# Products u and pooled of three slots inside the first attention slot, and projection transposes over several banks

## The chip, the cores and the metric

The kernel runs on all 8 NeuronCores of one Trainium2 chip, one program on all of them; no core talks to another. Each core has TensorE (PE), VectorE (DVE), ScalarE (ACT), GpSimd (POOL) and SyncE (SP), each with its own in-order queue; nearly all DMAs are issued from SP's queue. The metric is the time of one execution on the device, in microseconds of the slowest core, lower is better.

## The reference

One decoder block over x of 2 x 8192 x 1024. Only its first half is touched by the change:

```python
h = rmsnorm(x, norm1_g)
u, q, k, v, gl = split(h @ w_in)                  # 512 | 512 | 512 | 512 | 2048
mixed = ((trailing_mean(u, window_g) - u) @ pool_w) * pool_scale     # 4 groups, windows 2/4/8/16
ya = mixed @ w_branch_a
yb = differential_attention(qknorm(q), qknorm(k), v) @ w_branch_b    # 4 heads, causal, ALiBi
x = x + (sigmoid(gl_a + b) * ya + sigmoid(gl_b + b) * yb) @ w_out
x = x + relu(rmsnorm(x, norm2_g) @ w_ff1) ** 2 @ w_ff2
```

The trailing mean of a token block needs the 16 rows ahead of the block, the halo rows.

## The kernel before

Each core owns 2048 query rows of one sequence, as 16 blocks of 128 rows in 4 slots (3, 2, 1, 0; slot 3 holds the latest rows), and computes K and V of the whole sequence itself. A small recorder (`Prog.emit`, line 102) writes every instruction into its engine's queue in program order and derives the waits; all instructions therefore carry line 173. The order of the code is the order in each queue; nothing reorders it later.

**Projection (groups 0 to 15, line 615).** A group is 512 rows, computed by nine pieces (`proj_pieces`, line 427): v0 to v3 (8 products of 512 columns each, PSUM banks 5 and 6 in turn), k0 to k3 (8 products, banks 0 to 3) and q (32 products of 128 columns). K and Q are normed per head by `norm_tail`: a square on ACT, one product with a block of ones into bank 4 (`fin`, one piece later), Ln and Exp on ACT, one multiply on DVE. Between the pieces of group g the rows of group g+1 are normed (`norm_pieces`, line 373): `pa` loads 128 rows, squares and sums them on ACT and scales them on DVE; `pb` transposes the result with 8 products of 128 columns into one bank (`norm_B`) and lets DVE copy the bank out. `sched_AB` says after which piece each `pa` and `pb` stands. Line 403 picks the bank: 7, or from group 2 on 4 and 7 in turn. Groups 2 and 3 also carry one 128-row block of halo rows each, as a fifth `pa` and `pb`. Group 15 runs q first, then k, then v, with no rows to norm.

**Attention (640 tiles, line 1373).** Slots run 3, 2, 1, 0, four heads each; a head of slot s has 16(s+1) tiles, so slot 3 is tiles 0 to 255, slot 2 is 256 to 447, slot 1 448 to 575, slot 0 576 to 639. A full tile is 4 score products of 256 columns, one exponential of 1024 columns on ACT, and 8 products of 129 columns; the last 12 tiles of a head are smaller. Scores run two tiles ahead of the second products, in banks 0 to 3; banks 4 to 6 accumulate; bank 7 is left for other work. One tile per head (`emit_tri`) also needs a multiply on DVE.

**Background work.** After each tile, `pump` (line 1036) emits up to 1, 2, 3 or 4 products (slot 3, 2, 1, 0) from the queue `fq`, whose groups stand in a fixed order; a finished group must be read out of bank 7 before the next one starts. Groups are: halo (u of the halo rows, 4 x 8 products of 256 columns), u (u of a slot, 4 x 8 products of 512), pm (pooled times pool_w, 4 x 1), gate (16 x 8), br (16 x 4) and out (8 x 8). Each u group leaves a chain on DVE (copy, halo copy, 1 to 4 shifted adds, one subtract: list `dq`) that pm of that group needs. In slot 3 stand the halo groups and u and pm of slot 3 (`phase3`, tile 146); in `F4(s)` (line 1012), u and pm of slot s-1 stand between the out groups of slot s. `hooks` (function `at`) put other work at fixed tiles: `fold_load` and `fold_mul` scale w_u and the gate weights by norm1_g (load f32, multiply on DVE, write bf16 to DRAM as wub and wch; 10 parts of 1 MB in two buffers), `prep3` (tile 136) loads wub and h of slot 3 back. What is left in `fq` after tile 639 is emitted without a break by `drain_one` (line 1386): the tail. The first products of yb of a slot also wait for a tile (`nb`, 18 tiles after the slot's last one).

**MLP.** `p3b_comp` (line 1431) runs the two MLP products slot by slot; its last block writes 128 x 1024 f32 to `out` and ends the kernel.

Of the kernel before, what the change touches and what calls it, by code (L numbers as in the profile page):

```python
# [9 lines left out]
F32 = mybir.dt.float32  # L10
# [185 lines left out]
def build_nc():  # L196
# [35 lines left out]
    hsp = dbf("hsp", [NG * 128, 1024])  # L232

# [3 lines left out]
    with es:  # L237
# [4 lines left out]
                                     "lxr0", "lxr1", "lxr4", "lxr5", "lht0", "lwo0", "lwo1", "ldn0", "ldn1", "ldn2", "ldn3", "sx0", "sx1", "sx2", "sx3", "sx4", "sx5", "ldo0", "ldo1",  # L242
                                     "so0", "so1", "ld_g2", "ld_g1", "ld_sg"] + [f"lf{i}" for i in range(8)]
# [371 lines left out]
        for g in range(NG):  # L615
# [4 lines left out]
            if g > 1:  # L620
                tcount[0] = 0
# [59 lines left out]
        o_fs = [T0 + 16384, T0 + 24576]; o_fo = [T0 + 32768, T0 + 36864]  # L681
        fsv = [view(o, [2048], F32) for o in o_fs]; fov = [view(o, [2048], BF16) for o in o_fo]
        t_fs = [M.tok(o, 8192, "fs") for o in o_fs]; t_fo = [M.tok(o, 4096, "fo") for o in o_fo]
        t_wub = Tok("wub"); t_wch = [Tok(f"wch{i}") for i in range(8)]

        def fold_load(n):
            src = w_uc[:, n * 2048:(n + 1) * 2048] if n < 2 else w_gc[(n - 2) * 128:(n - 1) * 128, :]
            P.emit("sync", I("dma_start", out=fsv[n % 2], in_=src), writes=[t_fs[n % 2]], stream=f"fst{n % 2}")

        def fold_mul(n, q):  # L690
            k = n % 2
            nk = 4 if n < 2 else 8
            k0 = 4 * n if n < 2 else 0
            w_ = 2048 // nk
            step = nk // 4
# [918 lines left out]
```

How the kernel before makes its waits and increments, by code:

```python
        def run(eng):  # L159
            e = engobj[eng]
            for ins in self.q[eng]:
                for d in ins.waits:
                    e.wait_ge(sems[d.stream], val[id(d)])
                r = ins.fn(e)
                if ins.signal:
                    r.then_inc(sems[ins.stream], 16 if ins.stream not in ENGS else 1)
            for d in final_waits.get(eng, ()):
                e.wait_ge(sems[d.stream], val[id(d)])
```

## Time and profile before

| | us |
|---|---|
| median of 3 runs | 1648.64 |
| fastest and slowest of the 3 | 1645.39, 1814.97 |
| the profiled execution | 1644.89 |
| its span, slowest core (0) | 1643.3 |
| spans of the 8 cores | 1633.5 to 1643.3 |

| stretch of the span, us | what runs |
|---|---|
| 0 to 353 | projection |
| 353 to 609 | attention, slot 3 |
| 609 to 840 | slot 2 |
| 840 to 993 | slot 1 |
| 993 to 1064 | slot 0 |
| 1064 to about 1192 | tail |
| about 1192 to 1643 | MLP |

A row of the profile gives busy time of an engine and, after an arrow, what ended the idle time before it. PE counts as busy while a product is in its pipeline, so two queued products overlap and PE's share says little; the distance from one start to the next says more.

### The profile page before, as it was taken

To read this page: it belongs to the slowest core of one execution; us is meant where nothing else is said; L and a number is where in the kernel's file an instruction comes from. 1 tells how busy PE (TensorE), PEld (TensorE's weight loads), DVE (VectorE), ACT (ScalarE), POOL (GpSimd) and SP (SyncE) were. 2 spreads that over 40 slices of the span, in tenths; PEclk is the share of its full clock that TensorE was granted. 3 is DMA by queue.
4 is the path that set the end of the run, shared out by engine and by line. 5 is a ranking of instruction groups with operands and counts; after the bars stand their busy time and mean duration, and the time that the engine had idled before them with its cause. 6 is when DMAs were issued, how large, how long until landed. Compare 5 with 4: busy or idle time off the path is not lost.

```text
span 1643.3 us, 33020 instructions; the slowest of 8 cores (1633.5 to 1643.3 us)
## 1 busy us (share of the span) xinstructions
PE 1540.4 (94%) x11981; PEld 952.6 (58%) x12112; DVE 641.1 (39%) x1160; ACT 981.9 (60%) x1399; POOL 67.6 (4%) x109
## 2 busy tenths in 40 slices
PE   5889999999999989999999998889999999999999
PEld 2445555468778877777777776534444444444444
DVE  3555655541430421322433336645542151241321
ACT  5767777789998999888888887522131040230220
POOL 0000000000000000000100001101000000000000
PEclk9999999999999999999999999999999999999999
DMA  9446666328643412334452135365380211202002
GB/s 269 133 121 145 152 153 149 103 65 193 155 108 87 99 31 59 89 93 123 108 164 78 59 110 190 118 215 190 135 288 27 90 39 52 93 11 77 27 20 71
DMA packets 60799, 184.38 MB, mean 112 GB/s; under 512 B 22544, under 2 KB 23184, under 8 KB 56720
## 3 DMA queue, kind: packets, MB, share of 16 engines
q1 hardware_dynamic: 55808, 152.77, 29.6%
q0 software_dynamic: 4832, 29.50, 9.8%
q8 instruction: 100, 1.64, 0.4%
q14 instruction: 59, 0.48, 0.1%
HBM read 177.13 MB, written 47.32 MB: 137 GB/s over the span
## 4 chain that ended last, share of the span: by engine, by line
PE 72%; ACT 15%; issue 5%; DMA 4%; DVE 3%; ACTq 0%; DVEq 0%; SPq 0%
PE psum L173 72%; ACT arena L173 15%; DVE arena L173 3%; DMA arena<-xkv 2%; DMA arena<-wub 1%; DMA arena<-wch 0%; ACTq L163 0%; DMA wch<-arena 0%; DVEq L163 0%; SPq L173 0%; ACT L173 0%; SPq L163 0%
## 5 line engine op out<-in xcount | busy, mean ns | idle before, releaser
L173 PE MATMUL psum<-arena 128*128 128x512 bf16 (+3 forms) x11981 | 1540.4, 286 | 99.1 <-ACT arena L173 42.0
L173 PEld LDWEIGHTS psum<-arena 128*128 128x128 bf16 x12112 | 952.6, 98 | 686.4 <-issue 158.0
L173 ACT ACTIVATE arena<-psum,arena 128x1024 bf16<-128x1024 f32 (+4 forms) x709 | 637.5, 954 | 161.6 <-PE psum L173 149.5
L173 ACT ACTIVATE arena<-psum 128x512 bf16<-128x512 f32 (+1 forms) x292 | 166.6, 594 | 374.6 <-PE psum L173 346.7
L173 DVE SCALAR_TENSOR_TENSOR arena<-psum,arena 128x512 bf16<-128x512 f32 (+1 forms) x240 | 168.7, 709 | 242.6 <-ACT arena L173 163.4
L173 ACT ACTIVATE arena<-arena 128x1 f32<-128x1 f32 (+4 forms) x314 | 172.1, 562 | 65.9 <-DMA arena<-xkv 23.2
L173 DVE COPY arena<-psum 128x1024 bf16<-128x1024 bf16 (+5 forms) x162 | 97.5, 603 | 235.6 <-PE psum L173 233.9
L173 DVE TENSOR_TENSOR arena<-arena 128x512 bf16<-128x512 f32 (+7 forms) x213 | 143.8, 687 | 87.8 <-ACT arena L173 41.4
L173 DVE TENSOR_TENSOR arena<-psum,arena 128x512 f32<-128x512 f32 x32 | 22.1, 692 | 195.4 <-PE psum L173 195.4
L173 DVE SCALAR_TENSOR_TENSOR arena<-arena,psum 128x512 f32<-128x512 f32 x64 | 43.5, 686 | 130.8 <-PE psum L173 128.6
L173 DVE TENSOR_SCALAR arena<-arena 128x1024 bf16<-128x1024 f32 (+3 forms) x123 | 61.3, 501 | 45.2 <-ACT arena L173 39.2
L173 DVE SCALAR_TENSOR_TENSOR arena<-arena 128x128 f32<-128x128 f32 (+3 forms) x98 | 50.6, 517 | 16.7 <-POOL arena L173 9.6
L173 DVE CAST arena<-psum 128x512 bf16<-128x512 f32 x64 | 43.9, 687 | 11.7 <-PE psum L173 10.2
L173 POOL TENSOR_TENSOR arena<-arena 128x4 f32<-128x4 f32 (+1 forms) x32 | 26.3, 822 | 517.3 <-DVE arena L173 517.3
L173 POOL DMA_DIRECT2D w_b<-w x32 | 16.1, 504 | 405.6 <-ACT arena L173 405.3
L173 POOL DMA_DIRECT2D x1s<-arena x32 | 17.8, 556 | 199.2 <-DVE arena L173 186.5
L173 ACT ACTIVATION_READ_ACCUMULATOR arena<-arena 128x1 f32 x82 | 15.4, 188 | 0.0
L173 DVE TENSOR_SCALAR arena<-psum,arena 128x512 bf16<-128x512 f32 x11 | 8.2, 748 | 17.6 <-PE psum L173 17.5
L173 DVE COPY arena<-arena 64x512 bf16<-64x512 bf16 (+1 forms) x48 | 12.5, 260 | 6.5 <-ACT arena L173 3.8
L173 POOL DMA_DIRECT2D wob<-w_oc x4 | 3.4, 847 | 75.2 <-DVE arena L173 75.2
L173 POOL DMA_DIRECT2D wch<-w_abc x4 | 3.2, 791 | 79.6 <-DVE arena L173 79.6
L173 DVE DVE_READ_ACCUMULATOR arena<-arena 128x1 f32 x66 | 5.4, 83 | 0.0
(9 smaller groups left out, 10.6 us busy)
## 6 DMA issues: line engine op xcount, KB each, us to landing
arena<-xkv SPq DMA_DIRECT2D x64, 512.0 KB, 5.0
arena<-wch SPq DMA_DIRECT2D x32, 768.0 KB, 5.1
w_b<-w POOLq DMA_DIRECT2D x32, 512.0 KB, 5.7
arena<-w_b SPq DMA_DIRECT2D x32, 512.0 KB, 9.3
arena<-x1s SPq DMA_DIRECT2D x32, 512.0 KB, 4.4
arena<-w_gc SPq DMA_DIRECT2D x8, 1024.0 KB, 13.1
arena<-xkv SPq DMA_DIRECT2D x32, 256.0 KB, 5.1
x1s<-arena POOLq DMA_DIRECT2D x32, 256.0 KB, 3.5
```

Of the source, the lines that this page charges most:

```text
L173: return lambda e: getattr(e, name)(*a, **k)
```

## The change

1. **Banks of the transposes.** `pb` takes the bank from a running count n of transposed blocks: banks 0 to 3 for the four blocks of group 0, then 5 and 6 in turn (blocks 4 to 11), then 7, 4, 5, 6 in turn, and 7 for the halo blocks.
2. **Halo rows.** Their two `pa` and `pb` leave groups 2 and 3 and stand in group 15, `pa` after pieces 0 and 2, `pb` after 2 and 4.
3. **Fold.** 20 parts of 512 KB instead of 10 of 1 MB, with one buffer instead of two, at another place in SBUF.
4. **u and pooled.** `phase3` starts at tile 54 and holds halo, then u and pm of slot 2, slot 1 and slot 3. `mixed` of slots 2 and 1 is written to DRAM (`mxs`) after its last pm and read back ahead of the first out group of the slot before. `F4(3)` and `F4(2)` hold out groups alone, and two reloads of wub fall away.
5. **`pump`.** The last product of a u group waits while the chain of the group before is unfinished.
6. **Last block.** Its two halves are written to `out` by two DMAs, each after its own add.

```diff
                 def pb(dst=dst, t_dst=t_dst, st=st):
+                    n_ = tcount[0]
                     tcount[0] += 1
-                    norm_B(hbs[st["k"]], t_hb[st["k"]], dst, t_dst, 4 if late[0] and tcount[0] % 4 in (1, 3) else 7)
+                    bi = n_ if n_ < 4 else 5 + n_ % 2 if n_ < 12 else (7, 4, 5, 6)[n_ % 4] if n_ < 64 else 7
+                    norm_B(hbs[st["k"]], t_hb[st["k"]], dst, t_dst, bi)
...
-                if g == 2 or g == 3:
-                    NA = NA + [NH[g - 2]]; NB_ = NB_ + [NHB[g - 2]]
-                    sched_AB(A, NA, NB_, [0, 1, 2, 3, 5], [2, 3, 4, 5, 7])
-                else:
-                    sched_AB(A, NA, NB_, [2, 3, 4, 5] if g < 2 else [0, 1, 2, 3], [4, 5, 6, 7] if g < 2 else [2, 3, 4, 5])
+                sched_AB(A, NA, NB_, [2, 3, 4, 5] if g < 2 else [0, 1, 2, 3], [4, 5, 6, 7] if g < 2 else [2, 3, 4, 5])
             else:
-                A[1] = both(A[1], zero_qz)
-                A[2] = both(A[2], lambda: make_qz(0, 3, 0))
-                for a in A:
-                    a()
+                A[5] = both(A[5], zero_qz)
+                A[6] = both(A[6], lambda: make_qz(0, 3, 0))
+                sched_AB(A, NH, NHB, [0, 2], [2, 4])
...
-            seq += [("wu", 0, s), ("wo", 0, s), ("wo", 1, s)] if s > 1 else [("wu", 0, s)] if s > 0 else []
+            seq += [("wo", 0, s), ("wo", 1, s)] if s > 1 else [("wu", 0, s)] if s > 0 else []
...
+            if s > 1:
+                m0 = o[(0, 0)]["mms"][0]
+
+                def first_o():
+                    P.emit("sync", I("dma_start", out=view(o_mixed, [2048], BF16), in_=mxs[(s - 1) * 128:s * 128, :]), reads=[t_mxs[s - 1]],
+                           writes=[T["mixed"]], stream="mxi")
+                    m0()
+                o[(0, 0)]["mms"][0] = first_o
+                return [o[(hf, b)] for hf in range(2) for b in range(4)]
...
-                    if fq[0].get("chain") and (dq or tile_no[0] < dq_t[0] + 2):
+                    if len(fq[0]["mms"]) == 1 and (dq or tile_no[0] < dq_t[0] + 2):
                         return
...
+                if dq and g.get("chain") and cur_g[1] == len(g["mms"]) - 1:
+                    return
...
-        for n in range(10):
-            at(2 + 12 * n, lambda n=n: fold_load(n))
-            for q in range(4):
-                at(22 + 12 * n + q, lambda n=n, q=q: fold_mul(n, q))
+        for n in range(20):
+            t0 = 1 + 8 * n if n < 4 else 33 + 13 * (n - 4)
+            at(t0, lambda n=n: fold_load(n))
+            for q in range(2):
+                at(t0 + 6 + q, lambda n=n, q=q: fold_mul(n, q))
...
-        at(136, prep3)
-        at(200, half_gb)
+        at(3, load_small)
+        at(34, lambda: load_hT(2))
+        at(44, load_wu3)
+        at(120, half_gb)
...
         def phase3():
             fq.extend([grp_halo(g) for g in range(4)])
-            u = [grp_u(3, g, lambda: wu3, lambda: T["wu"]) for g in range(4)]
-            pm = [grp_pm(g) for g in range(4)]
-            fq.extend([u[0], u[1], pm[0], u[2], pm[1], u[3], pm[2], pm[3]])
-        at(146, phase3)
+            first = {}
+            for s, nxt in ((2, 1), (1, 3), (3, None)):
+
+                def more(nxt=nxt):
+                    if nxt:
+                        load_hT(nxt)
+                        first[nxt]["nb"] = tile_no[0] + 9
+                u = [grp_u(s, g, lambda: wu3, lambda: T["wu"], more if g == 3 else None) for g in range(4)]
+                first[s] = u[0]
+                pm = [grp_pm(g, (lambda s=s: spill_mixed(s)) if g == 3 and s < 3 else None) for g in range(4)]
+                fq.extend([u[0], u[1], pm[0], u[2], pm[1], u[3], pm[2], pm[3]])
+        at(54, phase3)
```

How the queues move, at the three places that matter. PE, end of the projection (group 15 and the first scores); 128x128 are q and the transposes, 128x512 are k, v and the norm products. Before:

```order
L173 MATMUL psum<-arena 128x128 x32
L173 MATMUL psum<-arena 128x512
L173 MATMUL psum<-arena 128x128 x32
L173 MATMUL psum<-arena 128x512 x70
L173 MATMUL psum<-arena 128x256 x12
```

After:

```order
L173 MATMUL psum<-arena 128x128 x32
L173 MATMUL psum<-arena 128x512 x19
L173 MATMUL psum<-arena 128x128 x8
L173 MATMUL psum<-arena 128x512 x18
L173 MATMUL psum<-arena 128x128 x8
L173 MATMUL psum<-arena 128x512 x33
L173 MATMUL psum<-arena 128x256 x12
```

Two sets of 8 transposes have come in, after k1 and after k3; in groups 2 and 3 the set that stood ahead of q (a row of x40, 8 + 32) is gone, and the row there is x32.

SP, start of attention (w_uc and w_gc are the f32 weights to be folded, wub and wch the folded ones, hsp the stored h). Before:

```order
L173 DMA arena<-w_uc 128x2048 x2
L173 DMA wub<-arena 128x2048
L173 DMA arena<-w_gc 128x2048
L173 DMA wub<-arena 128x2048
L173 DMA arena<-w_gc 128x2048
L173 DMA wch<-arena 128x2048
```

After:

```order
L173 DMA wub<-arena 128x1024
L173 DMA arena<-w_uc 128x1024
L173 DMA wub<-arena 128x1024
L173 DMA arena<-w_gc 128x1024
L173 DMA arena<-hsp 128x1024 x4
L173 DMA wch<-arena 128x1024
L173 DMA arena<-wub 128x4096
L173 DMA arena<-w_gc 128x1024
```

The reload of wub (128x4096), which the first background product needs, stood behind all ten parts and now stands behind five parts out of twenty, right behind the first write of wch.

DVE, third and fourth head of slot 2, where x of slot 2 is updated (psum,arena 128x512 is the read-out of an out group). Before:

```order
L173 SCALAR_TENSOR_TENSOR arena<-psum,arena 128x512 x2
L173 COPY arena<-psum 128x4x128
L173 COPY arena<-arena 128x4x16
L173 TENSOR_TENSOR arena<-arena 128x4x143
L173 TENSOR_TENSOR arena<-arena 128x4x141
L173 SCALAR_TENSOR_TENSOR arena<-arena 128x512
L173 TENSOR_SCALAR arena<-psum,arena 128x512
```

In slot 3, third head, after the change (TENSOR_TENSOR 128x512 is a fold multiply, RECIPROCAL belongs to the head that has just ended):

```order
L173 RECIPROCAL arena<-arena 128x8
L173 TENSOR_SCALAR arena<-arena 128x4
L173 TENSOR_TENSOR arena<-arena 128x512 x3
L173 COPY arena<-psum 128x4x128
L173 COPY arena<-arena 128x4x16
L173 COPY arena<-arena 64x4x128 x2
L173 TENSOR_TENSOR arena<-arena 128x512 x2
L173 TENSOR_TENSOR arena<-arena 128x4x143
```

The chain of a u group (copy, halo copy, adds) has left the out groups of slots 2 and 1 and stands between fold multiplies and the end of a head in slot 3.

## Rows read from the trace of the kernel before

**Rows 1.** The page's head: span of the slowest core and of all cores.
```profile
span 1643.3 us, 33020 instructions; the slowest of 8 cores (1633.5 to 1643.3 us)
```

**Rows 2.** Windows: us, busy (xcount) of PE, PEld, DVE, ACT, POOL, granted clock, DMA, GB/s.
```profile
353.00:609.00 256.00, 242.33 (x2862) 205.22 (x2864) 72.15 (x146) 243.43 (x257) 11.89 (x19) 0.99 0.49 110
609.00:840.00 231.00, 220.88 (x2309) 170.93 (x2325) 69.16 (x147) 197.49 (x210) 16.10 (x27) 1.00 0.39 94
1064.00:1190.00 126.00, 117.49 (x559) 53.66 (x571) 67.49 (x115) 30.72 (x48) 10.34 (x18) 1.00 0.54 183
```

**Rows 3.** ACT in slot 3, timeline: start, duration, xcount, [idle before]; the exponentials.
```profile
502.62 15.17 ACT L173 ACTIVATE arena<-psum,arena 128x1024 bf16<-128x1024 f32 x15 [0.80 <-PE psum L173]
570.80 9.86 ACT L173 ACTIVATE arena<-psum,arena 128x1024 bf16<-128x1024 f32 x9 [0.27 <-PE psum L173]
```

**Rows 4.** DVE timeline: first copy at the end of heads 1, 2 and 4.
```profile
410.46 0.56 DVE L173 COPY arena<-psum 128x387 f32<-128x387 f32 x1 [23.08 <-PE psum L173]
471.80 0.56 DVE L173 COPY arena<-psum 128x387 f32<-128x387 f32 x1 [17.64 <-PE psum L173]
604.57 0.56 DVE L173 COPY arena<-psum 128x387 f32<-128x387 f32 x1 [14.88 <-PE psum L173]
```

**Rows 5.** Waits of PE, 471 to 605 us (total, times, longest), then of ACT, 490 to 505.
```profile
PE psum L173 <- DMA arena<-wub: 2.5, 1, 2.5
PE psum L173 <- issue: 2.3, 1, 2.3
...
ACT arena L173 <- PE psum L173: 3.8, 2, 3.0
```

**Rows 6.** The chain of waits, after the tail: start, us, products merged.
```profile
1184.39 10.74 PE psum L173 x49
```

**Rows 7.** PE timeline, groups 0 to 3 and a later one: transposes after an idle time.
```profile
43.55 8.06 PE L173 MATMUL psum<-arena 128*128 128x128 bf16 x47 [1.55 <-DVE arena L173]
59.78 2.55 PE L173 MATMUL psum<-arena 128*128 128x128 bf16 x17 [1.28 <-DVE arena L173]
...
66.49 8.12 PE L173 MATMUL psum<-arena 128*128 128x128 bf16 x65 [0.84 <-DVE arena L173]
76.87 11.27 PE L173 MATMUL psum<-arena 128*128 128x128 bf16 x73 [2.26 <-ACT arena L173]
88.45 0.38 PE L173 MATMUL psum<-arena 128*128 128x512 bf16 x1 [0.32 <-ACT arena L173]
90.88 8.12 PE L173 MATMUL psum<-arena 128*128 128x128 bf16 x65 [2.05 <-ACT arena L173]
107.39 4.54 PE L173 MATMUL psum<-arena 128*128 128x512 bf16 x26 [0.80 <-ACT arena L173]
114.33 8.13 PE L173 MATMUL psum<-arena 128*128 128x128 bf16 x65 [2.41 <-ACT arena L173]
221.62 0.55 PE L173 MATMUL psum<-arena 128*128 128x128 bf16 x7 [0.64 <-ACT arena L173]
```

**Rows 8.** DVE and ACT around the transposes of group 0 and of group 7.
```profile
42.72 0.68 DVE L173 COPY arena<-psum 128x1024 bf16<-128x1024 bf16 x1
220.61 0.75 DVE L173 TENSOR_SCALAR arena<-arena 128x1024 bf16<-128x1024 f32 x1 [0.28 <-ACT arena L173]
```

**Rows 9.** DMA issues: xcount, KB each, median us to landing.
```profile
arena<-w_gc SPq DMA_DIRECT2D x8, 1024.0 KB, 13.1
arena<-w_uc SPq DMA_DIRECT2D x2, 1024.0 KB, 8.2
wub<-arena SPq DMA_DIRECT2D x2, 512.0 KB, 5.7
arena<-wub SPq DMA_DIRECT2D x4, 1024.0 KB, 5.1
out<-arena SPq DMA_DIRECT2D x16, 512.0 KB, 2.9
```

**Rows 10.** Waits of DVE in 353 to 471 us: total, times, longest.
```profile
DVE arena L173 <- DMA arena<-w_gc: 22.1, 4, 11.0
```

More of the change, by code:

```diff
@@ L679, in build_nc @@
         mhalf = small[:, 88:92]
[L681 to L683 removed]
+        o_fs = T0; o_fo = T0 + 67584
+        fsv = view(o_fs, [1024], F32)
+        fov = view(o_fo, [1024], BF16)
+        t_fs = M.tok(o_fs, 4096, "fs"); t_fo = M.tok(o_fo, 2048, "fo")
         t_wub = Tok("wub"); t_wch = [Tok(f"wch{i}") for i in range(8)]
@@ L686, in fold_load @@
         def fold_load(n):
-            src = w_uc[:, n * 2048:(n + 1) * 2048] if n < 2 else w_gc[(n - 2) * 128:(n - 1) * 128, :]
-            P.emit("sync", I("dma_start", out=fsv[n % 2], in_=src), writes=[t_fs[n % 2]], stream=f"fst{n % 2}")
+            m = n - 4
+            src = w_uc[:, n * 1024:(n + 1) * 1024] if n < 4 else w_gc[(m // 2) * 128:(m // 2 + 1) * 128, (m % 2) * 1024:(m % 2 + 1) * 1024]
+            P.emit("sync", I("dma_start", out=fsv, in_=src), writes=[t_fs], stream="fst0")
         def fold_mul(n, q):
-            k = n % 2
@@ L701, in fold_mul @@
-            if q == 3:
-                if n < 2:
-                    P.emit("sync", I("dma_start", out=wub[:, n * 2048:(n + 1) * 2048], in_=fov[k]), reads=[t_fo[k]], writes=[t_wub], stream=f"fwr{k}")
-                else:
-                    P.emit("sync", I("dma_start", out=wch[(n - 2) * 128:(n - 1) * 128, 0:2048], in_=fov[k]),
-                           reads=[t_fo[k]], writes=[t_wch[n - 2]], stream=f"fwr{k}")
+            m = n - 4
+            if n < 4:
+                step, w_, k0 = 1, 512, 2 * n + q
+            else:
+                step, w_, k0 = 2, 256, (m % 2) * 4 + 2 * q
@@ new lines, in fold_mul @@
+            gc = small[:, 28 + k0:28 + k0 + step].unsqueeze(2).broadcast_to([128, step, w_])
+            sl = slice(q * 512, (q + 1) * 512)
+            P.emit("dve", I("tensor_tensor", out=fov[:, sl].rearrange("p (k c) -> p k c", c=w_),
+                            in0=fsv[:, sl].rearrange("p (k c) -> p k c", c=w_), in1=gc, op=ALU.mult),
+                   reads=[t_fs, t_g1c], writes=[t_fo])
+            if q == 1:
+                if n < 4:
+                    P.emit("sync", I("dma_start", out=wub[:, n * 1024:(n + 1) * 1024], in_=fov), reads=[t_fo], writes=[t_wub], stream="fwr0")
+                else:
+                    P.emit("sync", I("dma_start", out=wch[(m // 2) * 128:(m // 2 + 1) * 128, (m % 2) * 1024:(m % 2 + 1) * 1024], in_=fov),
+                           reads=[t_fo], writes=[t_wch[m // 2]], stream="fwr0")
@@ L872, in flush_dq, with grp_pm @@
                     dq_t[0] = tile_no[0]
-        def grp_pm(g):
+        def grp_pm(g, after=None):
             st = {}
@@ L890, in fin @@
                            reads=[tb[st["b"]], t_small], writes=[t])
+                if after:
+                    after()
             g_ = G([f], fin)
@@ L1469, in piece @@
                                reads=[tb[bi]], writes=[t_ost[k]])
+                        if s == 0 and blk == 3:
+                            finals[2 + half] = P.emit("sync", I("dma_start", out=out[r0:r0 + 128, half * 512:(half + 1) * 512],
+                                                                in_=ost[k][:, half * 512:(half + 1) * 512]), reads=[t_ost[k]], stream=f"so{2 + half}")
+                    if s == 0 and blk == 3:
+                        return
                     finals[k] = P.emit("sync", I("dma_start", out=out[r0:r0 + 128, :], in_=ost[k]),
@@ L1495, in build_nc @@
                     a()
-        run = P.finalize(nc, sems, {"sync": [finals[0], finals[1]]})
+        run = P.finalize(nc, sems, {"sync": [finals[i] for i in range(4)]})
         @block.sync
```

30 lines of the change are left out of this document (13 added, 17 removed).

## The prediction

> **What bounds the kernel now.** The page's head comes first: 1643.3 us of span on the slowest core [rows 1], 1644.9 for the whole execution, so 1.6 us lie around the span. Then the windows by stage: in slot 3 ACT is busy 243.4 of 256 us, in slot 2 only 197.5 of 231, in the tail 30.7 of 126 [rows 2]. The reader is to see that ACT sets the pace in slot 3 and PE everywhere behind it. PE's own busy time can't show this, so the timeline is read for distances. In the tail and the MLP 49 products of 512 columns take 10.74 us [rows 6]: less the last one's 0.38 us that is 10.36/48 = 0.216 us from one to the next. In slot 3, 15 exponentials in a row take 15.17 us, 1.01 us a tile, where the background is idle or runs halo products; 9 in a row take 9.86 us, 1.10 us a tile, where one u product goes into each tile [rows 3]. So a tile of slot 3 has room for about 0.13 of the 0.22 us of a u product. The change takes work from where each product costs 0.216 us to where it costs part of that; the sum is about that difference.
>
> **Where the products go.** Counted in the order of both programs, the 1200 background products stand so: slot 3 73 before and 140 now, slot 2 286 and 292, slot 1 217 and 187, slot 0 83 and 105, tail 541 and 476. The tail loses 65.
>
> **Tail: -14.0.** Nothing runs beside PE there that could take over (ACT 31 of 126 us), and 541 x 0.216 = 117 of its roughly 126 us are products. 65 x 0.216 = 14.0 us. Bounds: 12 if one of the stalls at group ends comes back, 16 if the eleven groups that go take their share of the other 9 us with them.
>
> **Slot 3, more u and pm: +8.2.** The price comes from the heads in which it was paid. From the end of head 1 to the end of head 2 is 471.80 - 410.46 = 61.34 us without background; heads 3 and 4 together take 604.57 - 471.80 = 132.77 us, 10.1 more than 2 x 61.34 [rows 4]. Of these, 3.8 us are ACT's two waits behind the wait for wub at the first halo product, and 2.3 a wait of PE for nothing the profile shows [rows 5]. The remaining 4.0 to 4.1 us are one slot's 32 u and 4 pm products (32 halo products, at 1.01 us a tile, are free). Two more slots: +8.2. The tile rates give the same: 8 x 0.085 us and a gap of 0.27 us per u group [rows 3] is 0.95, times 8 groups 7.6, with 8 pm products. Bounds: 5 (more of them in small tiles at head ends) and 13 (each u and pm product at nearly its full 0.216).
>
> **Slot 3, DVE: +1.** Before, folds ended at tile 125, ahead of all background work; now fold multiplies, u chains and head ends share DVE's queue. DVE waited 22.1 us for w_gc in the first two heads [rows 10], and nobody minded. Now a late w_gc holds up the read-out of bank 7, behind which the next u group stands on PE, and once per head the mask multiply, behind which the tile stands. The parts are half as long and 13 tiles (13 us) apart, and 1 MB takes 13.1 us [rows 9], so such a wait should be rare. I take 1 us; 0 to 5.
>
> **Slot 3, the wait for wub: -2.8.** Before it cost ACT 3.8 us [rows 5]. Now wub is needed at tile 54, 353 + 54 x 1.01 = 407.5 us, and behind it stand five parts in one buffer, each a load, two multiplies and the write's issue, then a write's landing and the load of 1 MB. The first load can start when group 15 has read wv, at 352.5. Half-size parts are not in the trace: 1 MB takes 8.2 (w_uc) or 13.1 us (w_gc, while two overlap with writes), a 512 KB write 5.7 [rows 9], so I take 5.5 for a half load and 7.5 for a turn: 352.5 + 5 x 7.5 = 390, + 5.7 + 5.1 = 401, six us early. Bounds: turns of 6, 393, no wait; turns of 10, 413, 6 us and more. I take 1 us, a gain of 2.8; bounds -3.8 and +4. The Trainium skill (DMA: Bandwidth & Descriptors, "Anatomy of one DMA") speaks against cutting transfers: each pays about 2.0 us whatever its size, plus bytes at 436 GB/s. By that rule, as an estimate, 1 MB takes 4.4 us and a half 3.2, which would cost 20 us of DMA time over the stream of 20 parts but land wub near 385, no wait, and make the sum 1 us better; the trace's 8.2 and 13.1 are two to three times as long.
>
> **Slots 2 to 0: +1.5.** 586 background products before, 584 now, at 0.216 each: nothing. But the order fits worse: the first head of slot 1 now runs out of work that may start (yb of slot 2 waits 18 tiles), has 20 products instead of 49, and 24 of its 32 tiles none. There a full tile runs at ACT's 1.01 us while PE needs about 0.88 (4 x 0.108 + 8 x 0.056), so some 12 extra tiles x 0.13 = 1.5 us of PE are lost. Bounds -3 (the chains no longer delay read-outs there) and +4. Reading `mixed` back hides behind 7 more out groups (64 x 0.216 = 13.8 us); unhidden it would cost some 5 us.
>
> **Halo rows out of groups 2 and 3: -6.5.** In group 3 PE stands 0.80 us ahead of a norm product and 2.41 ahead of the halo transposes, in group 2 0.32 and 2.05 [rows 7]; the halo transposes need bank 4 right behind the norm product whose result ACT has yet to read. That is 5.6 us, and 16 transposes at 0.055 (seven take 0.55 us, the last 0.22 of it) are 0.9. A later group has one such wait, 0.64 us [rows 7]. The 2.26 at 76.87 belongs to the lambda computation and stays. Bounds -7.5, -5. **Into group 15: +2.2.** 0.9 for the transposes, and for each of the two sets a wait for its scaled rows like the 0.64 of a later group [rows 7], since ACT has the norms of q and k in a row there: 1.3. Bounds 0.9 and 4.
>
> **Banks: -2.** From group 4 on nothing: the 0.64 us wait ends 0.26 us after the scale of the rows themselves (220.61 + 0.75) [rows 7, 8], whatever the bank. In groups 0 and 1 transposes do wait for the copy out of bank 7: 1.55 in group 0; three in group 1, the first 1.28 and the last 0.84, 2.9 together [rows 7]. Of group 0's little comes through: the new banks 5 and 6 are those of v0 and v1, and v0 must then wait for the copy that ends at 43.40 [rows 8], against a start at 43.99. Group 1 keeps about 2, since ACT is the slower there. Bounds -4, 0.
>
> **End: -0.2.** The last write is 256 KB behind the last add instead of 512; 512 KB land in 2.9 us [rows 9]. Bounds -0.6, 0. The `pump` rule and the earlier loads of small tables lie beside slot 3's ACT and cost nothing by themselves.
>
> **Sum.** -14.0 + 8.2 + 1 - 2.8 + 1.5 - 6.5 + 2.2 - 2 - 0.2 = -12.6. From 1644.9 that is 1632.3. The median of the runs shown is 3.7 us above the profiled execution, the fastest 0.5.
>
> **Rivals.** (a) Slot 3 pays in full: each of the 72 products 0.216 us and each of the 16 new read-outs its 0.27 gap, 15.6 + 4.3 = 19.9 instead of 9.2, and the sum is -2: 1643. For it: the tile has room for only 0.13 us; against: heads 3 and 4 paid 4.1 for 36. (b) Slower than before: wub comes late. Turns as long as w_gc's 13.1 us plus 1.8 for multiplies and issue: 352.5 + 74.5 + 10.8 = 438, 30 us behind tile 54, and PE stands there with scores behind it: 1632.3 + 29 = 1661. It decides from turns of 11.5 us on, where the stall reaches 13.5 us and eats the sum. For it: DVE's 11 us wait for one w_gc part [rows 10]; against: those were full parts, two in flight. (c) More is hidden: u at the lower bound (-3), all of the start-up waits (-2), the tail with its stalls (-2), no wub wait and no DVE delay (-2): (-9 together) -21.6, 1623. (d) The change does not do what it says: group 15 stalls as groups 2 and 3 did, so the halo move gives nothing (+4.3): 1637, inside the forecast's own range.
>
> **Chances.** Forecast with (d) 0.62 (own range 1624 to 1640), (a) 0.17, (c) 0.14, (b) 0.07. Range 1618 to 1646: it holds the forecast, (c) and most of (a) and leaves out (b). Two per cent, about what a measurement of this kernel can tell from no change, is 33 us. Faster by more needs (c) and most other bounds at once: 0.05; slower by more needs (b) at its worst: 0.03; within: 0.92.
>
> **What would show it.** The tail shorter by 14 us with the same 0.216 spacing; slot 3's heads 2 to 4 at 63 to 66 us each where head 1 stays at 61.3; no PE wait on wub over 2 us at tile 54; groups 2 and 3 without a wait of over 1 us ahead of q; a wait of about 1.4 us in group 15. A slot 3 longer by 20 us, or a wait of PE on DVE or on wub of several us, makes the prediction wrong.

## The result and the profile after

The changed kernel takes 1634.8 us (median of 5 runs, 1633.25 to 1639.94), the kernel before 1647.0 in the same session. The ratio is 0.9941, 95% interval 0.9927 to 0.9955, which is 9.7 us of 1647.0 and inside two per cent; the medians lie 12.2 us apart. The forecast was 12.6 us less, 1632.3, and 1634.8 is 2.5 above it. The profiled execution took 1633.25 us.

The page's head; it answers to [rows 1]:

```profile
span 1631.7 us, 33211 instructions; the slowest of 8 cores (1622.2 to 1631.7 us)
```

The slowest core is another one now (5 instead of 0), and one core can have a stall that its neighbours don't have. So stages are compared below as means over the 8 cores; a stage begins where ACT's timeline shows the first exponential of its first tile, and all numbers are of the profiled executions.

| stage | before | after | change | forecast |
|---|---|---|---|---|
| projection, to the first exponential | 353.5 | 349.7 | -3.8 | -6.3 |
| slot 3 | 251.8 | 263.4 | +11.6 | +6.4 |
| slots 2, 1, 0 | 454.5 | 449.6 | -4.9 | +1.5 |
| tail and MLP | 579.9 | 565.3 | -14.6 | -14.2 |
| span, mean core | 1639.7 | 1628.0 | -11.7 | -12.6 |

The sum came out, but three of its four lines did not: the projection and slot 3 gave 2.5 and 5 us less than forecast, and slots 2 to 0 gave 6 us that were not forecast at all. (In one profile below, that of the projection part alone, two cores of one die were disturbed by 18 us; its means leave them out.)

Windows of core 5, slot 3, slot 2 and the first 126 us of the tail, as in [rows 2]: us, busy (xcount) of PE, PEld, DVE, ACT, POOL, granted clock, DMA share, GB/s.

```profile
352.00:618.00 266.00, 251.95 (x2936) 211.94 (x2936) 101.22 (x197) 249.96 (x257) 11.11 (x19) 0.99 0.53 126
618.00:850.00 232.00, 221.14 (x2323) 169.73 (x2321) 56.06 (x128) 198.76 (x213) 16.63 (x28) 1.00 0.44 108
1067.00:1193.00 126.00, 118.91 (x580) 54.51 (x581) 69.80 (x121) 31.59 (x51) 12.49 (x22) 1.00 0.59 195
```

Where slot 3 had 72 us of DVE in [rows 2], it has 101 now, and slot 2 has 56 instead of 69: the chains have moved. PE's timeline in groups 0 to 3 of core 5, as in [rows 7]:

```profile
43.52 9.31 PE L173 MATMUL psum<-arena 128*128 128x512 bf16 x39 [1.42 <-DVE arena L173]
65.50 8.34 PE L173 MATMUL psum<-arena 128*128 128x512 bf16 x67 [0.78 <-ACT arena L173]
76.01 19.00 PE L173 MATMUL psum<-arena 128*128 128x128 bf16 x133 [2.17 <-DVE arena L173]
98.10 14.12 PE L173 MATMUL psum<-arena 128*128 128x128 bf16 x106 [0.21 <-ACT arena L173]
```

The waits of 2.05 and 2.41 us ahead of q are gone, as forecast; the one of the lambda computation (2.26 before, 2.17 here) stays. What it cost to put the halo blocks elsewhere stands in group 15. PE and DVE of core 5 there (TENSOR_SCALAR 128x1024 scales the halo rows, the MEMSETs zero Qz, CAST reads out a bank of v):

```profile
332.87 0.74 DVE L173 TENSOR_SCALAR arena<-arena 128x1024 bf16<-128x1024 f32 x1
333.76 6.17 PE L173 MATMUL psum<-arena 128*128 128x128 bf16 x26 [1.93 <-DVE arena L173]
340.58 0.74 DVE L173 TENSOR_SCALAR arena<-arena 128x1024 bf16<-128x1024 f32 x1
341.47 6.00 PE L173 MATMUL psum<-arena 128*128 128x128 bf16 x33 [1.54 <-DVE arena L173]
346.57 0.91 DVE L173 MEMSET arena<- 128x1024 bf16 x1 [0.16 <-issue]
347.65 0.91 DVE L173 MEMSET arena<- 128x1024 bf16 x1 [0.16 <-DVE arena L173]
348.48 0.63 DVE L173 CAST arena<-psum 128x512 bf16<-128x512 f32 x1
349.25 2.00 PE L173 MATMUL psum<-arena 128*128 128x512 bf16 x9 [1.78 <-DVE arena L173]
```

Three waits, 5.25 us together. All eight cores have them; with smaller ones, PE's waits in groups 14 and 15 are 6.7 us on the mean core, where the kernel before has 0.64. On core 5 the first is dearer than its 1.93: the window 330 to 340 shows

```profile
330.00:340.00 10.00, 7.22 (x31) 3.00 (x28) 2.94 (x5) 6.87 (x16) 0.00 (x0) 0.83 0.00 1
```

that is, a granted clock of 0.83. A third of these 10 us ran at 1.2 GHz, which is 1.7 us lost on top of the wait. Cores 2, 4 and 7 have the same 0.83 there, the other four 1.00 behind the same wait.

In slot 3, two places stand out in the lengths of the tiles. The first is the third tile of head 4 (tile 194), 1.5 to 2.0 us too long on every core. DVE, PE and ACT of core 1 (COPY 128x512 is the read-out of a u group, 128x387 that of an accumulator at the end of a head):

```profile
539.99 0.69 DVE L173 COPY arena<-psum 128x512 f32<-128x512 f32 x1 [4.11 <-PE psum L173]
540.78 0.20 DVE L173 COPY arena<-arena 128x64 f32<-128x64 f32 x1
541.08 1.60 DVE L173 TENSOR_TENSOR arena<-arena 128x572 f32<-128x572 f32 x2
542.60 1.75 DVE L173 COPY arena<-psum 128x387 f32<-128x387 f32 x3
543.30 0.33 PE L173 MATMUL psum<-arena 128*128 128x129 bf16 x3 [0.59 <-DVE arena L173]
545.37 2.12 ACT L173 ACTIVATE arena<-psum,arena 128x1024 bf16<-128x1024 f32 x2 [1.39 <-PE psum L173]
```

The accumulators could be read only after the halo copy and two adds of a u chain. The second place is tile 201, where cores 0, 2, 5 and 6 lose 2 to 6 us and the others 0.5 us or less. SP, DVE, PE and ACT of core 5:

```profile
538.74 0.32 SPq L173 DMA_DIRECT2D wch<-arena  x1
542.77 1.74 SPq L173 DMA_DIRECT2D arena<-hsp  x4
544.60 0.38 SPq L173 DMA_DIRECT2D arena<-w_gc  x1
...
555.75 1.90 DVE L173 TENSOR_TENSOR arena<-arena 128x512 bf16<-128x512 f32 x3 [5.52 <-DMA arena<-w_gc]
558.77 0.75 DVE L173 TENSOR_SCALAR arena<-psum,arena 128x512 bf16<-128x512 f32 x1
559.66 3.54 PE L173 MATMUL psum<-arena 128*128 128x512 bf16 x22 [5.05 <-DVE arena L173]
561.25 1.12 ACT L173 ACTIVATE arena<-psum,arena 128x1024 bf16<-128x1024 f32 x1 [5.82 <-PE psum L173]
```

The buffer was free for the next gate part once the write issued at 538.74 had landed, but the load was issued at 544.60, behind the loads of h, and landed 11 us later. The order is the same on every core: where this load took 6.0 to 6.5 us (cores 1, 3, 4, 7) nothing stalls, where it took 8.4 to 11.0 (cores 0, 2, 5, 6) the tile does. DVE stood at the fold multiply, the read-out of bank 7 behind it, PE at bank 7, ACT at the scores behind that.

DMA issues of after, as in [rows 9]: count, KB each, median us to landing.

```profile
arena<-w_gc SPq DMA_DIRECT2D x16, 512.0 KB, 5.6
arena<-w_uc SPq DMA_DIRECT2D x4, 512.0 KB, 5.0
arena<-wub SPq DMA_DIRECT2D x2, 1024.0 KB, 6.2
out<-arena SPq DMA_DIRECT2D x2, 256.0 KB, 2.0
```

### The profile page after: what moved, and what is told of

The parts are those of the page before. It is cut to its first block, busy times and chain, and to the rows that moved or that the text cites. A ratio compares the mean times of both kernels' runs of the same rounds, so it can differ in the third digit from the quotient of the medians.

```text
span 1631.7 us, 33211 instructions; the slowest of 8 cores (1622.2 to 1631.7 us)
## 1 busy us (share of the span) xinstructions
PE 1543.4 (95%) x12112; PEld 952.2 (58%) x12112; DVE 639.8 (39%) x1161; ACT 989.5 (61%) x1398; POOL 66.7 (4%) x109
## 4 chain that ended last, share of the span: by engine, by line
PE 77%; ACT 9%; DMA 6%; issue 4%; DVE 4%; SPq 0%; ACTq 0%; DVEq 0%; POOL 0%; POOLq 0%
PE psum L173 77%; ACT arena L173 9%; DVE arena L173 4%; DMA arena<-w_gc 2%; DMA arena<-xkv 1%; DMA arena<-wch 1%; DMA arena<-w_uc 1%; DMA wch<-arena 1%; DMA arena<-wub 0%; SPq L173 0%; ACTq L163 0%; DVEq L163 0%; POOL arena L173 0%; SPq L163 0%; POOLq L163 0%
## 5 line engine op out<-in xcount | busy, mean ns | idle before, releaser
L173 PE MATMUL psum<-arena 128*128 128x129 bf16 (+3 forms) x12112 | 1543.4, 287 | 84.9 <-DVE arena L173 49.8
L173 DVE TENSOR_TENSOR arena<-arena 128x512 bf16<-128x512 f32 (+6 forms) x213 | 142.8, 687 | 106.9 <-DMA arena<-w_gc 36.1
L173 DVE TENSOR_TENSOR arena<-psum,arena 128x512 f32<-128x512 f32 x32 | 22.1, 692 | 196.0 <-PE psum L173 196.0
L173 DVE TENSOR_SCALAR arena<-arena 128x1024 bf16<-128x1024 f32 (+4 forms) x123 | 61.3, 501 | 39.2 <-ACT arena L173 33.5
L173 DVE CAST arena<-psum 128x512 bf16<-128x512 f32 x64 | 43.9, 686 | 13.2 <-PE psum L173 11.7
L173 DVE COPY arena<-arena 64x512 bf16<-64x512 bf16 (+1 forms) x48 | 12.1, 255 | 7.5 <-ACT arena L173 4.6
```

Of the source, the lines that this page charges most:

```text
L173: return lambda e: getattr(e, name)(*a, **k)
```

## The experiments

Every ratio is to the kernel before, on the same chip.

### The two parts apart

`e_proj` is the kernel before with items 1 and 2 of the change, `e_attn` the changed kernel without them.

```diff
-                    norm_B(hbs[st["k"]], t_hb[st["k"]], dst, t_dst, 4 if late[0] and tcount[0] % 4 in (1, 3) else 7)
+                    bi = n_ if n_ < 4 else 5 + n_ % 2 if n_ < 12 else (7, 4, 5, 6)[n_ % 4] if n_ < 64 else 7
+                    norm_B(hbs[st["k"]], t_hb[st["k"]], dst, t_dst, bi)
...
-                if g == 2 or g == 3:
...
+                A[5] = both(A[5], zero_qz)
+                A[6] = both(A[6], lambda: make_qz(0, 3, 0))
+                sched_AB(A, NH, NHB, [0, 2], [2, 4])
```

(`e_proj` applies these hunks to the kernel before, `e_attn` takes them back in the changed one.)

> The kernel before with the projection part alone: new banks of the transposes, halo blocks in group 15, zeroing and first copy of Qz after pieces 5 and 6. Theory (the two parts are independent and the projection gave only 3.8 us in the two traces, mean over the cores): the first exponential 3.8 us earlier, everything behind it as before, time 4 us lower than before, ratio 0.9975. The prediction's terms (-6.5 + 2.2 - 2): 6.3 us lower, 0.996. Rival, the halo move gives nothing and only the start-up banks count: 2 us lower, 0.999.

> The changed kernel with the old projection (old banks, halo blocks in groups 2 and 3). Theory: first exponential as in the kernel before (353.5 us on the mean core), slot 3 longer by 11.6, slots 2 to 0 shorter by 4.9, tail shorter by 14.6: 8 us lower than before, ratio 0.995. The prediction's terms (-14 + 8.2 + 1 - 2.8 + 1.5 - 0.2): 6.3 us lower, 0.996. Rival, the parts interact (the late halo rows or the moved zeroing make slot 3 worse): more than 10 us lower, 0.994 or less.

Measured: `e_proj` 0.9978 (0.9962 to 0.9994), first exponential at 350.3, rest as before. `e_attn` 0.9954 (0.9940 to 0.9968): first exponential 352.9, slot 3 263.3, slots 2 to 0 450.5, tail and MLP 565.4. The stages show that the parts don't touch each other: what one does to its stages it does with and without the other. By the ratios they are -3.6 and -7.6 us of 1646.4, and the whole change -9.7, each to about 2.5. The projection gives about 3.5, not 6.3.

### Was it bank 4?

The prediction put the waits of [rows 7] ahead of the halo transposes on bank 4, which the norm product still held. So the halo blocks go back to groups 2 and 3, on bank 7, which the norm products don't use.

```diff
+                    if own != "halo":
+                        tcount[0] += 1
+                    bi = 7 if own == "halo" else n_ if n_ < 4 else 5 + n_ % 2 if n_ < 12 else (7, 4, 5, 6)[n_ % 4]
...
+                if g == 2 or g == 3:
+                    NA = NA + [NH[g - 2]]; NB_ = NB_ + [NHB[g - 2]]
+                    sched_AB(A, NA, NB_, [0, 1, 2, 3, 5], [2, 3, 4, 5, 7])
...
-                A[5] = both(A[5], zero_qz)
+                A[1] = both(A[1], zero_qz)
```

> The changed kernel with the halo blocks back in groups 2 and 3, but on bank 7, and zeroing of Qz after piece 1 of group 15 as before. Theory (in the kernel before the waits of 2.05 and 2.41 us were the conflict of two uses of bank 4, and group 15 pays 8.5 us for the halo blocks and for the zeroing behind its norms): groups 2 and 3 at about 22 and 20.5 us, group 15 as before, first exponential 6 us earlier than in the changed kernel (about 343.5 on the mean core), time 6 us lower than the changed kernel, ratio to before 0.989 to 0.990. Rival, a fifth block of rows in a group costs 2 us or more whatever its bank (ACT has five norms of rows besides q and k): groups 2 and 3 at 23 to 24 us, and the time 2 to 3 us lower than the changed kernel, 0.992.

Measured: 0.9956 (0.9931 to 0.9982); groups 2 and 3 take 24.6 and 23.8 us (before 25.6 and 24.0, after 21.5 and 19.8), groups 14 and 15 37.6 (before 37.6, after 46.1), and the first exponential comes at 349.4 as in the changed kernel. The theory fell: with a free bank the wait is still there, and the two groups together are only 1.2 us shorter than before. DVE and PE of core 0, group 3:

```profile
107.49 0.75 DVE L173 SCALAR_TENSOR_TENSOR arena<-psum,arena 128x512 bf16<-128x512 f32 x1 [2.04 <-ACT arena L173]
108.16 0.74 DVE L173 TENSOR_SCALAR arena<-arena 128x1024 bf16<-128x1024 f32 x1
109.05 4.20 PE L173 MATMUL psum<-arena 128*128 128x128 bf16 x41 [1.93 <-DVE arena L173]
```

The scale of the halo rows stands on DVE behind the multiply of a k norm, which waits 2.04 us for ACT; PE starts 0.15 us after the scale ends. It is the picture of group 15. So the new theory was: not the bank, but the rows, which come too late wherever their norm stands among the norms of q and k. It says that more distance between norm and transposes takes the wait away. The edit against `e_halo23`:

```diff
-                    sched_AB(A, NA, NB_, [0, 1, 2, 3, 5], [2, 3, 4, 5, 7])
+                    sched_AB(A, NA, NB_, [0, 1, 2, 3, 4], [2, 3, 4, 5, 8])
```

> As the run with the halo blocks back in groups 2 and 3 on bank 7, but their norm starts one piece earlier (after piece 4) and their transposes stand at the end of the group, behind q (after piece 8). Theory now (not the bank: the scaled rows stand on DVE behind the multiplies of the k norm, 1.94 us later than PE wants them; with four pieces between norm and transposes they are long ready): groups 2 and 3 about 3 us shorter each than in that run (21.6 and 20.3 us), group 15 as in the kernel before (37.6 us), first exponential near 343 on the mean core of an undisturbed die, 6 us earlier than in the changed kernel; time near 1628, ratio 0.989 to 0.990. Rival, the fifth block costs ACT its 2 us and ACT sets the pace of these groups: 23 to 24 us each, ratio as that run or 0.993.

Measured: 1626.5 us, 0.9881 (0.9863 to 0.9898). First exponential at 343.0, 10.5 us ahead of before; groups 2 and 3 take 22.6 and 20.6, groups 14 and 15 37.5. PE of core 4, group 3, where the halo transposes stand inside the first row, between q and the v pieces of group 4:

```profile
106.61 10.43 PE L173 MATMUL psum<-arena 128*128 128x512 bf16 x76 [0.56 <-ACT arena L173]
117.43 19.00 PE L173 MATMUL psum<-arena 128*128 128x128 bf16 x133 [0.38 <-DVE arena L173]
```

No stop ahead of them. The theory holds: the same two blocks cost about 7 us in groups 2 and 3 with two pieces between norm and transposes, and about 2 us with four (22.6 + 20.6 against 21.5 + 19.8 without them). The rival (ACT sets the pace, 23 to 24 us each) falls as a price, though not without a trace: of the 2 us that are left 0.9 are the transposes, and in group 2 seven of the eight cores have a new wait of 0.5 to 1.5 us for ACT ahead of a norm product.

### The zeroing of Qz

```diff
-                P.emit("dve", I("memset", Qz[k], 0.0), writes=[t_Qz[k]])
+                P.emit("pool", I("memset", Qz[k], 0.0), writes=[t_Qz[k]])
```

> The changed kernel with the two zeroings of Qz on POOL instead of DVE. Theory (a v piece of group 15 waits 1.94 us for a read-out that stands behind two zeroings of 0.91 us each on DVE): first exponential 1.9 us earlier, time 1.9 us lower than the changed kernel, ratio to before 0.993. Rival, the wait only moves to another read-out or to ACT: 0.5 us or nothing, 0.994.

Measured: 0.9940 (0.9918 to 0.9962), which can't tell 1.9 us from nothing. The trace can: the wait of 1.78 us is gone from every core, and groups 14 and 15 take 44.7 instead of 46.1 on the mean core.

### Slot 3: products, folds, head ends

First the price of the 72 products, by leaving them out (`e_no21`):

```diff
-                o[(0, 0)]["mms"][0] = first_o
...
-        at(34, lambda: load_hT(2))
+        at(34, lambda: load_hT(3))
...
-            for s, nxt in ((2, 1), (1, 3), (3, None)):
+            for s, nxt in ((3, None),):
```

> The changed kernel without u and pooled of slots 2 and 1 (left out: 64 u and 8 pm products, 8 chains, the writes and the reads of mixed; the branch products of slots 2 and 1 then use slot 3's mixed). It measures what the 72 products cost in slot 3, all in all. Prediction's price (8.2 plus 1 for DVE): slot 3 at 263.4 - 9.2 = 254 us on the mean core. Theory (1 to 1.1 us for each group of 8 plus 1.5 us at tile 194 and on the mean core 2.5 us at tile 201): 263.4 - 12.5 = 251. Rival, each product pays its full 0.216 us and each read-out 0.27 (19.9): 243.5, which is below four heads without background (4 x 61.3 = 245).

Measured: slot 3 249.9 on the mean core, heads of 61.1, 64.8, 62.3 and 61.8; the theory's 251 is nearer than the prediction's 254, and the rival's 243.5 falls. Next, the loads of the fold (`e_fold`):

```diff
-            at(t0, lambda n=n: fold_load(n))
+            if n == 0:
+                at(t0, lambda n=n: fold_load(n))
             for q in range(2):
                 at(t0 + 6 + q, lambda n=n, q=q: fold_mul(n, q))
+            if n < 19:
+                at(t0 + 7, lambda n=n: fold_load(n + 1))
```

> The changed kernel, but each part of the fold is loaded right behind the write of the part before it, 6 tiles earlier for the gate parts and ahead of the loads of h. Theory (slot 3's spread of 259.7 to 269.4 us over the cores is one late gate part at tile 201, for which the fold multiply keeps DVE while bank 7 and the mask multiply wait behind it): on every core slot 3 at 259 to 261, PE's waits for DVE in slot 3 at the 2.5 to 2.8 us that the good cores have, slowest core 4 to 5 us lower, ratio 0.991. Rival, the loads take longer whenever they are issued, because of contention: some cores still wait 3 us or more, ratio 0.994.

Measured: slot 3 259.6 to 262.7 on the 8 cores, 260.3 on the mean, where the changed kernel had 259.7 to 269.4. PE's waits in slot 3 (total, times, longest) on core 5, first of after, then of this run:

```profile
PE psum L173 <- DVE arena L173: 7.8, 10, 5.0
```

```profile
PE psum L173 <- DVE arena L173: 3.5, 8, 1.0
```

The stall is gone on every core. Yet the ratio is 0.9938 (0.9918 to 0.9958): the tail is 2.4 us longer (118.8 against 116.4 to the MLP's first read-out), and there PE's waits for wch are 3.4 us on the mean core instead of 2.2 (4.5 at once on core 0), and the lower clock costs 1.9 us instead of 0.9. Neither expectation had that: slot 3 went as the theory said, the time as the rival did.

The two runs and the two kernels split slot 3: 251.8 before; 249.9 without the products of two slots (-1.9, wub and an earlier start of slot 3's own); 260.3 with them (+10.4); 263.4 with late fold parts (+3.1). Of the 3.1, 1.9 lie in head 4, where tile 201 is, and 0.8 in head 1, where cores 0 and 6 wait for wub in after and not in `e_fold`: the terms wub and fold don't separate cleanly. Last, the ends of heads (`e_fin1`):

```diff
         def lazy_step():
             turn[0] += 1
-            if dq and (turn[0] % 2 or not fnq):
+            if dq and any(0 <= e - tile_no[0] - 1 < 3 for e in ends):
+                pass
+            elif dq and (turn[0] % 2 or not fnq):
                 flush_dq(1)
```

> The changed kernel, but no step of a u chain is put on DVE in the last three tiles of a head. Theory (at the end of head 3 the copies of the accumulators stand behind halo copy and two adds of the chain, 1.5 to 2 us on every core): tile 194 at the length of the other first tiles of a head, slot 3 shorter by 1.5 to 2 us on every core, ratio 0.993. Rival, the wait is for bank 7's read-out or the chain comes back at the next pm: less than 0.5 us.

Measured: 0.9934 (0.9913 to 0.9956). Tile 194 has its normal length, but slot 3 is only 0.8 us shorter (262.6), since a fold part is late on more cores (at tile 205 on five of them now, where PE waits 3.8 to 5.3 us for DVE), and slot 1 is 0.6 longer, with 184 products of 512 columns in it instead of 180. Inconclusive for the time; for the place it shows what stood there.

### Why slots 2 to 0 became shorter

```diff
-                while k < POOL_W[g]:
+                while k < (POOL_W[g] if s == 3 else 1):
```

> The kernel before without the shifted adds of the u chains of slots 2, 1 and 0 (left out: 10 adds a slot on DVE; pooled is then taken from u itself). Theory (slots 1 and 0 became 7.0 us shorter by the change, 224.2 to 217.2, because the chains no longer hold up the read-outs on DVE there): slots 1 and 0 together 4 to 7 us shorter than in the kernel before, PE's waits for DVE in them (6.2 us) halved, slot 2 also 1 us shorter. Rival (the gain is the order: 8 products fewer in slots 1 and 0, and tiles without work at the start of slot 1): slots 1 and 0 at 223 to 224 us as before.

Measured: slots 1 and 0 take 224.3 us as before (224.2), slot 2 231.3 (230.3). By the letter of the expectation the rival wins. But `pump` fills what is gained, since a group of u can end as soon as the chain ahead of it is done: the trace has 615 products of 512 columns in slots 2 to 0 instead of 591. At 0.216 us each, what is not background is 455.6 - 132.8 = 322.8 us, against 454.5 - 127.7 = 326.8 before and 449.6 - 584 x 0.216 = 323.5 after. By this count 4.0 us went with the adds. It is an estimate, as no run shows that a product costs 0.216 in these slots, and 1.5 of the 4.0 are the clock: on seven of the eight cores of the kernel before a third of 10 us of slot 0 ran at 1.2 GHz (1.7 us lost on each), in this run and after on none. Core 4, the window 1040 to 1050 before:

```profile
1040.00:1050.00 10.00, 7.25 (x60) 5.11 (x58) 7.73 (x15) 5.01 (x7) 0.00 (x0) 0.83 0.34 130
```

And PE's waits for DVE in slots 1 and 0, which the theory wanted halved, fell only by 1.5 us here, but by 4.0 with the change. Core 4, before, in this run and after (837 to 1062, after 843 to 1061):

```profile
PE psum L173 <- DVE arena L173: 6.8, 15, 1.3
```

```profile
PE psum L173 <- DVE arena L173: 5.3, 12, 1.5
```

```profile
PE psum L173 <- DVE arena L173: 2.8, 9, 0.8
```

So the adds are part of what left, and not shown to be most of it. The tail then had 24 products (5.2 us) less to do and took as long as before (580.0 against 579.9): PE's waits for wch there grew by 5.2 us on the mean core. Core 4, of the kernel before and then of this run:

```profile
PE psum L173 <- DMA arena<-wch: 1.6, 3, 0.8
```

```profile
PE psum L173 <- DMA arena<-wch: 7.0, 4, 3.5
```

### Together

`e_best` is `e_halo8` with the early fold loads, the rule at head ends (slot 3's heads alone), the second half of w_out loaded six groups later in the tail, and the lambda computation cut in two (the hunks that are not shown above, against the changed kernel):

```diff
             P.emit("act", I("activation", out=small[:, 4:6], in_=small[:, 4:6], func=AF.Exp), reads=[t_lamc], writes=[t_lamc])
+
+        def lam_calc2():
             P.emit("dve", I("tensor_tensor", out=small[:, 3:4], in0=small[:, 5:6], in1=small[:, 4:5], op=ALU.subtract),
...
-                A[0] = both(A[0], lam_calc)
+                A[0] = both(A[0], lam_calc); A[4] = both(A[4], lam_calc2)
...
-        sched[5] = [load_wo]
+        sched[5] = [lambda: load_wo(0)]; sched[11] = [lambda: load_wo(1)]
...
```

`e_best2` cuts the lambda computation one instruction earlier, against `e_best`:

```diff
-            P.emit("act", I("activation", out=small[:, 4:6], in_=small[:, 4:6], func=AF.Exp), reads=[t_lamc], writes=[t_lamc])
...
         def lam_calc2():
+            P.emit("act", I("activation", out=small[:, 4:6], in_=small[:, 4:6], func=AF.Exp), reads=[t_lamc], writes=[t_lamc])
```

> The run with the halo transposes behind q, and besides: each fold part loaded right behind the write before it; no step of a u chain in the last three tiles of a head of slot 3; the lambda computation cut in two (its last steps on DVE, which wait for an exponential on ACT, after piece 4 of group 2 instead of piece 0); the two halves of w_out loaded at two places of the tail instead of one. Theory: slot 3 at 259 us on every core instead of 260 to 265, group 2 at 20.5 instead of 22.6 us, the tail's wait of 4 us for a gate part halved: slowest core 6 to 8 us below that run (1626.5), ratio to before 0.983 to 0.985. Rival, the cores then move together and wait longer for each other's loads in the tail, as the run with the early fold loads did (tail 2.4 us longer): gains of 3 us, 0.986.

> The combined run, but the exponential of the lambda computation on ACT goes with its last steps to the place after piece 4 of group 2. Theory (in the combined run the wait of 2.16 us in group 2 stayed, because the exponential itself still stood on ACT after piece 0: there ACT waits 1.43 us for two small DVE operations that stand behind the norm multiplies, and the square of the next rows stands behind it): group 2 at 20.3 us instead of 22.4, every core 2 us lower, or 3.7 where the wait was followed by a stretch at the lower clock; time 1618 to 1620, ratio to before 0.983 to 0.985. Rival (the rows themselves are late in group 2, whatever the lambda computation does): group 2 at 22 us and the ratio 0.986 to 0.988 as before.

Measured: `e_best` 0.9875 (0.9852 to 0.9899), mean core 1616.4 in the profile against 1622.7 of `e_halo8`: slot 3 257.8, tail 115.5, but group 2 still 22.4. ACT of core 4 shows why: its exponential waited for the two small DVE operations, and the square of the next rows stood behind it.

```profile
70.79 1.15 ACT L173 ACTIVATE arena<-arena 128x2 f32<-128x2 f32 x2 [1.43 <-DVE arena L173]
```

`e_best2` takes 1621.0 us, 0.9838 (0.9820 to 0.9856), 10 parts in 1000 below the changed kernel with intervals that don't meet; that of `e_best` it does meet. Group 2 takes 21.7 on the mean core and 20.8 to 22.1 on seven of the eight, where 20.3 was expected. Its wait ahead of the transposes is 0.64 us instead of 2.16, but some 8 us later every core has a new wait for DVE, 0.9 to 1.7 us, so half of the wait only moved. The tail's wait for wch on core 4, in `e_halo8` and then in `e_best2`:

```profile
PE psum L173 <- DMA arena<-wch: 4.0, 1, 4.0
```

```profile
PE psum L173 <- DMA arena<-wch: 0.7, 1, 0.7
```

One core of its profile shows rival (b) in small. Core 5, waits and then the window 390 to 410:

```profile
PE psum L173 <- DMA arena<-wub: 7.5, 1, 7.5
```

```profile
390.00:410.00 20.00, 12.39 (x129) 10.38 (x127) 1.39 (x2) 10.81 (x14) 0.49 (x1) 0.74 0.67 184
```

The wait is 7.5 us and the clock 0.74 over 20 us, 5.2 us more: this core's slot 3 takes 267.0, the others' 257.5 to 259.0.

## Why the prediction was right, and where it was not

**The total** fell inside the forecast's own range, 2.5 us off, because errors of both signs met: on the mean core the projection and slot 3 came out 7.7 us dearer than forecast, slots 2 to 0 and the tail 6.8 cheaper. That they nearly cancel is luck. By terms, measured on the mean core:

| term | forecast | measured | shown by |
|---|---|---|---|
| tail | -14.0 | -14.6 with the end | the two traces, `e_attn` |
| slot 3, u and pm, with head ends | +8.2 | +10.4 | `e_no21`, `e_fold` |
| slot 3, DVE and folds | +1 | +3.1 | `e_fold`, with some of wub |
| slot 3, wub | -2.8 | -1.9, with the earlier start of slot 3's own u | `e_no21` |
| slots 2 to 0 | +1.5 | -4.9 | the two traces, `e_nochain` in part |
| halos out of 2 and 3 | -6.5 | -8.3 | `e_halo23`, `e_halo8` |
| halos into 15 | +2.2 | +8.5 | `e_halo8`, `e_qz` |
| banks, start-up | -2 | -2.1 | `e_proj` |
| groups 4 to 13 | 0 | -1.9 | the two traces |
| end | -0.2 | about -0.5 | the two traces |

**Its own signs say less than right.** Heads 2 and 3 of slot 3 took 65.1 and 66.1 us, at the top of the forecast 63 to 66, head 4 took 70.3. And it named, as what would make it wrong, a slot 3 longer by 20 us or a wait of PE on DVE or wub of several us: PE waits 5.05 us on DVE on core 5 and 3.5 on wub on core 6, whose slot 3 is 20.3 longer. The mean core's is 11.6 longer. So the total held and the account of slot 3 in part did not.

**Tail, start-up and end: right.** Products at 0.216 us on a stretch that PE bounds were the safest term. The end: from the end of the last add to the end of the span are 2.4 us now and 2.9 before.

**Wub: no stall on most cores, with a wrong turn.** A half load took the 5.0 to 5.6 us that were assumed, but a turn 9 to 10 us in the mean, not 7.5, and the reload was issued near 401 on core 5: no wait there, 1.3 and 3.5 on cores 0 and 6. By the Trainium skill (DMA: Bandwidth & Descriptors, "Anatomy of one DMA"), whose figures are for DMAs issued from GpSimd, a half takes an estimated 3.2 us; the trace, where SP issues them, shows 5.0 to 5.6. The 3.8 us that the change was to save were ACT's wait on core 0, whose slot 3 was the longest of the eight (255.8 us, the mean 251.8): on the mean core PE waited 1.5 us for wub before and 0.6 after. So the 1.9 in the table are not wub alone.

**Slot 3, u and pm: inside its bounds (5 to 13), 2 too low.** The price per product was right where u goes into full tiles; 1.5 of the 2.2 missing are tile 194, which the prediction looked for at the mask multiply and not at the read-out of the accumulators.

**Slot 3, folds: the mechanism was right, its size not.** The step "such a wait should be rare" took the period of 13 tiles against the 13.1 us of a whole part, but not what is issued on SP between write and load: four loads of h that this change itself puts there. With the load right behind the write it is gone.

**Slots 2 to 0: outside its bounds (-3 to +4).** The prediction counted products, found 586 and 584 (by their place in the trace 591 and 584, 1.5 us; the seven out groups ahead of `mixed` are 56 products and 12.1 us, not 64 and 13.8, but PE never waited for it) and took the idle tiles at the start of slot 1 as the main effect. The gain of the chains leaving was only a bound. It is 3.3 us after taking off the 7 products at 0.216, of which 1.5 are the lower clock in slot 0. What the prediction left out is seen: PE's waits for DVE in slots 1 and 0, 6.8 us before and 2.8 after on core 4. That the adds made them is shown for 1.5 us (`e_nochain`). For the rest the cause stays open: copies, subtracts and read-outs of u and pm left as well, and no run took those alone away.

**The halo rows: the step that failed.** "The halo transposes need bank 4 right behind the norm product" is not why PE waited: on a free bank it waits 1.93 instead of 2.41 (`e_halo23`). The rows come late, because their scale stands on DVE behind a multiply that waits for ACT. With the right cause the price in group 15 would have been read off groups 2 and 3: the same norms, the same wait. The prediction took 0.64 from a later group, where the rows are normed between v pieces, with no norm multiply on DVE ahead of them. Add 1.78 us for the zeroing, moved with them and costed at nothing, and 1.7 at the lower clock on four of the cores, 0.9 on the mean core. So moving the halos moved the cost: -8.3 + 8.5. That is rival (d), which the forecast held at +4.3, and groups 4 to 13 gave 1.9 that were forecast at nothing; what frees them there was not tried, and 0.6 of it appears in `e_attn` with the old banks.

## What to carry to other kernels

When a wait is to go, take it away alone before believing its name: the releaser in a row says what came last, and a resource that was also busy then may be innocent; here one line (two more pieces between norm and transposes) was worth 6.4 us at the first exponential, where the move of the same work was worth nothing. A transfer or a memset that is moved must be looked up in every queue that it enters, with what will stand in front of it. And a gain can be lost again in a stretch that is fed by loads: in `e_nochain` 5.2 us of products left the tail and 5.2 us of waits for loads came in.

## What was not expected of the hardware

The same wait has two prices. In the kernel before, group 2 stands 2.05 us ahead of the halo transposes on core 0 and on core 5. The window 90 to 100 of core 5, and PE's row in it:

```profile
90.00:100.00 10.00, 9.13 (x65) 5.71 (x66) 4.86 (x8) 4.85 (x10) 0.00 (x0) 0.83 0.18 53
```

```profile
90.87 9.66 PE L173 MATMUL psum<-arena 128*128 128x128 bf16 x66 [2.05 <-ACT arena L173]
```

On core 0 the same run of 65 products takes 8.12 us [rows 7] and its granted clock there is 1.00; on core 5 it takes 9.66 at 0.83. PE had stood still for 2.05 us before both, and only core 5 then ran a third of the 10 us at 1.2 GHz. Summed over windows of 10 us, the loss by the lower clock is 4.7 us on the mean core of the kernel before, 3.9 after and 1.7 in `e_best2`. In groups 2 and 3 alone it is 2.1 before and 0.4 after, which is why halos out of them gave 8.3 where the waits and transposes alone were 6.5.
